# Later table loads, an earlier low part and columns by transposes in a hybrid diffusion step

### What does this kernel compute?

```python
def adaln(cond, w, b):
    m = jax.nn.silu(cond) @ w + b
    return [t[:, None, :] for t in jnp.split(m, 6, axis=-1)]

for layer in range(DEPTH):
    shm, scm, gm, shf, scf, gf = adaln(cond, w_ada[layer], b_ada[layer])   # for each group
    h = rmsnorm(y, g_pre_mix[layer]) * (1 + scm) + shm
    # layer 0: attention (neighbourhood with position table rpb, and sliding window with sink)
    # layer 1: a bidirectional gated linear recurrence
    y = y + gm * rmsnorm(mixer(h), g_post_mix[layer])
    h = rmsnorm(y, g_pre_ffn[layer]) * (1 + scf) + shf
    y = y + gf * rmsnorm(ffn(h, w_ff1[layer], w_ff2[layer]), g_post_ffn[layer])
```

### What was edited?

The position table (`rpb`) and the small tables are issued once the first pair is ready instead of at the start. The low part of the first weight half is taken between the two pairs. The columns come from four transposes of the biased sums, and VectorE adds the four groups' columns where it copied before.

```diff
-            pool.dma_start(flip[:, :], A["flip"]).then_inc(const_landed, 16)
-            pool.dma_start(window[:, :], A["window"]).then_inc(const_landed, 16)
-            pool.dma_start(rope_cos[:, :], A["rope_cos"]).then_inc(const_landed, 16)
-            pool.dma_start(rope_sin[:, :], A["rope_sin"]).then_inc(const_landed, 16)
-            pool.dma_start(sink, A["sink_b"].rearrange("a k g -> a (k g)").broadcast_to([P, 8])).then_inc(const_landed, 16)
...
             ada_loads(1)
+            pool.wait_ge(xt_ready, 1)
+            ada_loads(2)
+            pool.dma_start(flip[:, :], A["flip"]).then_inc(const_landed, 16)
+            pool.dma_start(window[:, :], A["window"]).then_inc(const_landed, 16)
+            pool.dma_start(rope_cos[:, :], A["rope_cos"]).then_inc(const_landed, 16)
+            pool.dma_start(rope_sin[:, :], A["rope_sin"]).then_inc(const_landed, 16)
+            pool.dma_start(sink, A["sink_b"].rearrange("a k g -> a (k g)").broadcast_to([P, 8])).then_inc(const_landed, 16)
             load_rpb(0)
             load_rpb(1)
-            ada_loads_of("att_in_0")
+            ada_loads(3)
...
-                        mm = nc.tensor.matmul(to[:, NG * m:NG * m + NG], ada_sum[0:rows, m * P:(m + 1) * P],
-                                              sel_half[0:rows, :], start=True, stop=True)
+                        mm = nc.tensor.transpose(to[:, m * P:m * P + rows], ada_sum[0:rows, m * P:(m + 1) * P],
+                                                 ident[0:rows, 0:rows])
...
-                    V.tensor_copy(flat[:, at:at + 4 * NG], ps[4 if b in ATT_ADA else 5][:, 0:4 * NG]).then_inc(ada_fin, 1)
+                    parts = ps[4 if b in ATT_ADA else 5][:, :].rearrange("p (m j k) -> p m k j", m=4, k=32)
+                    V.tensor_reduce(flat[:, at:at + 4 * NG].rearrange("p (m g) -> p m g", g=NG),
+                                    parts[:, :, 0:NG, 0:ada_rows_of(b) // 32], AX, ALU.add).then_inc(ada_fin, 1)
...
-                for j in range(2 * q, 2 * q + 2):
+                def modulate(j):
...
+
+                modulate(2 * q)
+                if q == 0:
+                    split_early("att_in_0", 0, 1)
+                    rest(0)
+                    modulate(1)
+                else:
+                    modulate(2 * q + 1)
+                    rest(2 * q)
                 rest(2 * q + 1)
...
-            steps(V.tensor_copy(sel_r[:, :], sel[:, 0:2]))
-            V.tensor_scalar(sel_half, sel_half, 0.5, None, ALU.mult).then_inc(sel_ready, 1)
+            V.tensor_copy(sel_r[:, :], sel[:, 0:2]).then_inc(sel_ready, 1)
```

More of the change, by code:

```diff
@@ L228, in hybrid_step @@
         sel_r = sb("sel_r", [P, 2], fp32r)
-        sel_half = sel[:, 0:2]
         vec_a = sb("vec_a", [P, 96])
@@ L1690, in norm_first @@
                     e.then_inc(mod_ready, 1)
-                rest(2 * q)
+                modulate(2 * q)
[6 more added lines that the diff above has]
+                    rest(2 * q)
                 rest(2 * q + 1)
```

### Where does the old version spend its time?

One profiled execution on the slowest core, in us unless ns is written; L12 is line 12 of the kernel. 1 busy time (PEld: TensorE's weight loads), 2 busy tenths in 40 slices (PEclk: granted clock), 3 DMA queues, 4 the chain that ended last, 5 costly groups with the idle time before them and its releaser, 6 DMA issues.

```text
span 2396.8 us, 30700 instructions
## 1 busy us (share of the span) xinstructions
PE 2317.5 (97%) x12055; PEld 1817.2 (76%) x12055; DVE 1612.3 (67%) x2296; ACT 1055.2 (44%) x1428; POOL 84.9 (4%) x142
## 2 busy tenths in 40 slices
PE   6999999999999999999999999899999999999998
PEld 2766666778888887777776777776888888888886
DVE  3455754577677777767677768877777655555555
ACT  2432343433434344444343357844344444545443
POOL 2000000000000000000000011000000000000000
PEclk8999999999999999999999999999999999999999
DMA  8899887877686868777876967657776665555653
GB/s 304 310 338 340 307 313 269 320 265 267 231 292 230 278 218 294 256 262 274 301 259 225 317 215 248 203 178 233 256 226 222 206 186 184 194 192 181 206 193 106
DMA packets 306623, 593.22 MB, mean 248 GB/s; under 512 B 21520, under 2 KB 21776, under 8 KB 306224
## 3 DMA queue, kind: packets, MB, share of 16 engines
q1 hardware_dynamic: 300528, 576.91, 70.3%
q0 software_dynamic: 5952, 14.36, 2.0%
HBM read 587.76 MB, written 3.42 MB: 247 GB/s over the span
## 4 chain that ended last, share of the span: by engine, by line
PE 84%; DMA 6%; DVE 5%; ACT 3%; issue 1%; SPq 1%; DVEq 0%; POOL 0%; ACTq 0%; POOLq 0%
PE bank L768 22%; PE bank L758 14%; PE bank L760 14%; PE bank L759 14%; PE bank L770 11%; PE bank L704 4%; DMA raw<-in_w_ada 3%; DVE w_lo L1401 2%; DMA raw<-in_w_att_in 1%; SPq L544 1%; PE bank L785 1%; PE bank L743 1%; DMA raw<-in_w_att_out 1%; ACT w_hi L1090 1%; PE bank L913 1%
## 5 line engine op out<-in xcount | busy, mean ns | idle before, releaser
L1401 DVE TENSOR_TENSOR w_lo<-raw,w_hi 128x1024 fp32r<-128x1024 f32 x712 | 864.7, 1221 | 365.9 <-ACT w_hi L1090 361.6
L1090 ACT ACTIVATE w_hi<-raw 128x1024 fp32r<-128x1024 f32 x712 | 744.0, 1055 | 774.1 <-PE bank L770 326.1
L768 PE MATMUL bank<-xt,w_hi 128*128 128x512 f32 x2560 | 914.3, 401 | 9.4 <-DVE R L1435 4.8
L770 PE MATMUL bank<-xt,w_lo 128*128 128x256 f32 x2560 | 717.9, 280 | 0.0
L758 PE MATMUL bank<-w_hi,xt 128*128 128x512 f32 x1568 | 622.1, 397 | 17.9 <-DVE w_lo L1401 15.6
L759 PE MATMUL bank<-w_lo,xt 128*128 128x512 f32 x1568 | 612.2, 390 | 0.0
L760 PE MATMUL bank<-w_hi,xt 128*128 128x512 f32 x1568 | 612.2, 390 | 0.0
L768 PEld LDWEIGHTS bank<-xt,w_hi 128*128 128x128 f32 x2560 | 481.4, 188 | 157.9 <-issue 24.2
L770 PEld LDWEIGHTS bank<-xt,w_lo 128*128 128x128 f32 x2560 | 484.0, 189 | 0.4
L758 PEld LDWEIGHTS bank<-w_hi,xt 128*128 128x128 f32 x1568 | 295.1, 188 | 135.4 <-issue 41.6
L760 PEld LDWEIGHTS bank<-w_hi,xt 128*128 128x128 f32 x1568 | 295.2, 188 | 63.2
(11 more groups left out here) (205 smaller groups left out, 1024.2 us busy)
## 6 DMA issues: line engine op xcount, KB each, us to landing
raw<-in_w_ff SPq DMA_DIRECT2D x512, 512.0 KB, 4.9
raw<-in_w_ada SPq DMA_DIRECT2D x312, 512.0 KB, 6.6
raw<-in_w_att_in SPq DMA_DIRECT2D x72, 512.0 KB, 5.5
raw<-in_w_rec_in SPq DMA_DIRECT2D x64, 512.0 KB, 6.6
R<-in_w_ada SPq DMA_DIRECT2D x96, 256.0 KB, 5.8
raw<-in_w_att_out SPq DMA_DIRECT2D x32, 512.0 KB, 6.8
raw<-in_w_rec_out SPq DMA_DIRECT2D x32, 512.0 KB, 4.1
gate<-in_w_ada SPq DMA_DIRECT2D x48, 256.0 KB, 5.8
```

Source lines behind the costliest of these rows:

```text
L768: nc.tensor.matmul(ps[m][:, :], w_hi[:, h, k, m * P:(m + 1) * P], xt[:, c, :], start=(begin and k == 0), stop=False)
L770: mm = nc.tensor.matmul(ps[m][:, 0:NG * T], w_lo[:, h, k, m * P:(m + 1) * P], xt[:, c, 0:NG * T], start=False, stop=(end and k == 1))
L1090: nc.scalar.activation(w_hi[:, n % NSPLIT, :, :], raw[:, T4.p % NRAW, 2 * q:2 * q + 2, :], ACT.Copy)\
L1401: V.tensor_tensor(w_lo[:, n % NSPLIT, :, :], raw[:, T4.p % NRAW, 2 * q:2 * q + 2, :], w_hi[:, n % NSPLIT, :, :].bitcast(fp32), ALU.subtrac ...
```

### How fast was the old version?

| | before |
|---|---|
| three runs, us | 2396.72 (median), 2392.74 to 2400.33 |
| the profiled execution, us | 2398.62 (span 2396.8) |
| busy share TensorE / its weight loads / VectorE / ScalarE | 97% / 76% / 67% / 44% |
| chain that ended last | PE 84%, DMA 6%, DVE 5%, ACT 3% |
| TensorE busy by stretch: 0-45, 45-106, 106-200 us | 23.3, 60.5, 90.8 us |
| moved in the same stretches | 337, 302, 318 GB/s |
| column products (L743) | 256 passes |

### What happened to the run time?

Run time went down by 0.58%.

| | before | after |
|---|---|---|
| median, us | 2396.72 | 2381.91 |
| lowest to highest, us (five runs each) | 2392.74 to 2400.33 | 2380.96 to 2384.26 |
| ratio | | 0.9942, 95% interval 0.9931 to 0.9953 |

The kernel is faster by 13.9 us by the ratio (0.0058 of 2396.7 us; 11.3 to 16.5 by the interval's ends). The medians in this text are of five to ten runs (19 for the kernel before in the experiments), not of three. The profiled execution of the changed kernel has a span of 2380.1 us.

A forecast was written before the change was run, and what follows sets the result against it. Transfers were taken to bound the kernel from start to first projection, TensorE later (97% busy). The start's 4 us plus the columns' 8.5 us make 12.5 us, from 2396.7 to 2384 us; 2376 to 2391 in 8 of 10 cases.

The forecast's parts named there:

- The columns: 32 blocks' result columns: four transposes replace eight two-column passes, saving 11 us, of which 8.5 us kept after transfer waits.
- The start: Up to the first main matmul at 45.5 us: tables moved later and low part taken earlier, together 4 us less.
- The later tables: Before the first main matmul: position table and small tables, 0.7 MB, leave the stretch, about 2 us at 337 GB/s.
- The late place of the tables: During the first half's twelve matmuls, with buffers full: the tables pass there and should cost little.
- The fear that the weight stream would be held up: Transfer waits after 100 us: late tables in 256-byte pieces make each grow, 8 us lost, 2405 us; slower has chance 0.04.
- The low part between the pairs: Before the first matmul: TensorE no longer waits for the second pair's modulation or subtraction, about 2 us.
- The second half was ready in time: First weight tile: the second half's low part should be ready before the first half's twelve matmuls of 0.43 us end.
- The duration: Column step of each block: four transposes should take 0.44 us where eight passes take 0.79 us.
- The count: TensorE time over all 32 blocks: 0.35 us saved for each, 11 us, nearly all on the chain.
- The loss: Where a transfer ends a wait just after the columns, as at 117 us: part given back, 8.5 us of 11 kept.

### Why was the forecast right, and where its terms were off?

**The main cause.** The kernel is 13.9 us faster by the ratio because its start is shorter and because the columns take less TensorE time, in parts that the runs do not tell apart in size. With the start's two changes alone it took 2387.9 us against 2396.8 before (8.9 us less, 6.0 to 12.0); with the transposes alone 2389.2 us (7.0 less, 4.1 to 9.6). The start is shorter because the tables no longer slow the last tile of conditioning weights on the way to the first main matmul, and because the first low part is taken earlier. The forecast was 2384 us, the result 2381.9 us.

**The later tables: the mis-sized term.** The forecast gave them 2 us: 0.7 MB at the mean rate of the start. Moved alone, they brought the first main matmul from 45.5 to 41.2 us, 4.25 us, and the kernel to 2389.2 us (6.2 less, 3.6 to 8.9). What failed is the step from bytes to time at a mean rate. While the tables passed, all transfers together ran at 235 to 325 GB/s instead of 385: six slices of 1.5 us with 1652 GB/s in all where 2322 are usual, so 1.0 MB was not moved, 2.6 us at 387 GB/s. With the 0.7 MB, 1.8 us at that rate, this is 4.4 us. Replacing the position table's eight transfers over 64 partitions by two over all 128, at the same place and with the same bytes, restored the rate (386 GB/s from 25 to 38 us, against 336) and cut the last half tile's time from issue to landing from 12.36 to 10.61 us; eight transfers with rows of 2 KB instead of pieces of 256 bytes, over 32 partitions each, gave 350 GB/s. So their number or their width counts; what the short pieces cost by themselves was not separated. For the small tables, 15 to 18 us, no run changed their shape; with all tables moved the stretch ran at 391 GB/s where it had 262.

The Trainium skill's page DMA: Bandwidth & Descriptors, section Rules for kernel authors, says to join many small transfers into one large one, and to use one transfer over 128 partitions rather than two over halves. The traces agree, 386 against 336 GB/s for all transfers together.

**The late place of the tables.** The forecast was that they cost little behind the first matmuls. That held: TensorE was busy for 60.98 of the 61 us from 45 to 106 us. The fear that the weight stream would be held up did not come true: with the tables alone moved, TensorE's waits for conditioning weights from 60 us on were 1.6 us, against 3.4 us before.

**The low part between the pairs.** Forecast 2 us. The trace of this part alone shows 2.1 us from the biased sum to the first matmul once column products that ran at a granted clock of 0.50 are taken out, and the kernel took 2393.6 us (3.1 less, 0.7 to 5.3). The second half was ready in time, as forecast.

**The columns.** The duration was right: four transposes took 0.44 us, as read from eight transposes elsewhere that took 0.88 us. The count was a little short: blocks with 64 rows went from 0.98 to 0.39 us, so that the TensorE time saved is 26 x 0.35 + 6 x 0.59 = 12.6 us and not 11. Kept of it were 7.0 us alone, or 6.0 us on top of the start (2387.9 to 2381.9), where the forecast kept 8.5; 8.5 lies inside the interval of the transposes alone (4.1 to 9.6), so this difference is not clear of noise.

The loss was forecast at waits for transfers, and part of it is there: from 60 us on TensorE waited 6.1 us for halves of conditioning weight tiles in the changed kernel and 1.8 us with the start's changes alone, 5.3 us with the transposes alone and 3.4 us before. The forecast did not have the other part: at 234 us TensorE stood 1.7 us, as I read it because VectorE had not made the rows of a gate product, the granted clock fell to a mean of 0.79 over 8 us, and 3.8 us of the lead were gone. These are single executions, and the place differs between them: between 497 and 2036 us, where the transposes take 7.0 us less of TensorE (16 blocks), the kernel with the transposes alone is 0.8 us faster than the one with the start alone, and the changed kernel 4.7 us. Why is not settled.

**Sum.** The start was put too low (4 us, measured 6.3 at the first matmul and 8.9 at the end, at least 6.0 by the interval), the columns by the medians 1.5 to 2.5 us too high. The two errors partly cancel. So the mechanisms were right, and that 2384 us came within 2.1 us of the result is in part luck.

**A trap in reading two traces.** Between the same two products of TensorE (at 497 and 2036 us in the kernel before) its profiled execution takes 1538.9 us. The five other kernels without the transposes, which do the same work there, take 1535.0 to 1536.0 us, so 3 to 4 us of what they seem to gain in that stretch is the one execution that they are compared with. Leads between single executions so far behind the change were therefore not counted as gains of the change; the ratios were.

### What carries over to other kernels?

Tables that are not needed at once should not pass while the first weights are awaited, and their price is not their bytes: look at the rate of all transfers while they pass, and where it dips, try few transfers over all partitions in place of many narrow ones. A product with a 0/1 table that only brings rows to columns is worth replacing by a transpose with the sum taken in the copy behind it, when it stands between other TensorE work. In a stage where engines and transfers run neck and neck, TensorE time saved turns in part into waits for the next of them, and here one such wait of 1.7 us was followed by 3 us (238 to 241 us) at a granted clock of 0.50.

### What did the runs show of the hardware that was not expected?

Eight transfers of 64 KB on GpSimd's queue brought the total rate down from 386 to 336 GB/s; with rows of 2 KB over 32 partitions instead of pieces of 256 bytes over 64 it was 350, and in two transfers of 256 KB over 128 partitions, again with rows of 2 KB, it was 386. The number or the width of the transfers matters; which of these two, and what the pieces add, was not tried. From 25 to 38 us GpSimd's queue moved the same 288 packets in either of the eight-transfer forms, and 192 with the two.

The products with two columns are slower with 64 rows (0.98 us for eight passes) than with 128 (0.79 us), while the transposes are slightly faster (0.39 against 0.44 us).

With two groups of four transposes between the matmuls from 45 to 106 us, the granted clock of the changed kernel was 1.00 over that stretch.
